# Delta rule of a hybrid streaming layer: Lrep in two transfers, another order on DVE and GpSimd, other PSUM banks, a smaller correction of X

### What does this kernel compute?

```
S_t = e^{g_t} S_{t-1} + beta_t k_t (v_t - e^{g_t} S_{t-1}^T k_t)^T,   o_t = S_t^T q_t / sqrt(128)
```

### Which lines change?

The diff does five things in `delta_rule`.

1. The one transfer that fills Lrep becomes two: rows 0 to 7 of each block, then rows 8 to 15, with a semaphore each. The substitution waits for the first before row 1 and for the second before row 8. The wait of `bounce` for an earlier broadcast goes by the second.
2. POOL's `on` also waits for sq2 of chunk c+2, the last coefficient.
3. On DVE the order is now: rows 8 to 10, qe, norms, rows 11 to 15, coefficients.
4. In PHASES, dS stands before G. The order of PE's instructions stays; only pairs change: in a middle slot dS takes the pair that kT had, X that of dS (it waits for S instead of L), G that of qS (it waits for qe), and P4_ that of G (it waits for L).
5. The correction X5_ (two groups of four heads, 128 x 128) becomes X5, on the 64 x 64 corner of X, one bank; it is the only part of X that Y6 reads afterwards. DVE adds it with one instruction on 64 partitions instead of two on 128.

```diff
-        blocks_out, blocks_in = s.sem("blocks_out"), s.sem("blocks_in")
+        blocks_out, blocks_in = s.sem("blocks_out"), [s.sem(f"blocks_in{u}") for u in range(2)]
...
-        PHASES = ["kS", "qT", "kT", "qS", "y", "D", "G", "dS", "Ay", "oT", "X", ... "Y5_", "X5_", "A", "P6", "aT", "Y6"]
+        PHASES = ["kS", "qT", "kT", "qS", "y", "D", "dS", "G", "Ay", "oT", "X", ... "Y5_", "X5", "A", "P6", "aT", "Y6"]
...
                 if c >= 2:
-                    sp.wait_ge(blocks_in, 16 * (c - 1))
+                    sp.wait_ge(blocks_in[1], 16 * (c - 1))
...
-                sp.dma_start(Lrep[:], blocks_d[c % 2].rearrange("b i h k -> b (i h k)")[:, None, :]
-                             .to_broadcast([NB, BASE, BASE * HEADS * BASE])).then_inc(blocks_in, 16)
+                n = BASE // 2
+                for u in range(2):
+                    rows = slice(n * u, n * u + n)
+                    sp.dma_start(Lrep[:, rows], blocks_d[c % 2, :, rows].rearrange("b i h k -> b (i h k)")[:, None, :]
+                                 .to_broadcast([NB, BASE, n * HEADS * BASE])).then_inc(blocks_in[u], 16)
...
                     if live(c + 1):
                         DVE.wait(pool, c + 1, f"x{BASE - 1}")
+                    if live(c + 2):
+                        DVE.wait(pool, c + 2, "sq2")
                     POOL.done(pool.tensor_tensor(o[:, (c - 1) % 2], o[:, (c - 1) % 2], orr[:, :, None].to_broadcast(full), ALU.mult), c - 1, "on")
...
                 for i in rows:
+                    if i % (BASE // 2) == (1 if i < BASE // 2 else 0):
+                        dve.wait_ge(blocks_in[2 * i // BASE], 16 * (c + 1))
                     if i == 1:
-                        dve.wait_ge(blocks_in, 16 * (c + 1))
                         ACTS.wait(dve, c - 1, "Yx")
...
                 if live(c + 1):
-                    substitute(c + 1, range(BASE // 2, BASE - 2))
+                    substitute(c + 1, range(BASE // 2, BASE // 2 + 3))
+                if live(c):
+                    PE.wait(dve, c - 2, "oT1")
+                    for g in G2:
+                        PE.wait(dve, c, f"qS{g}")
+                        DVE.done(dve.tensor_tensor(o[:, c % 2, half(g)], bank(at("qS", c, g)), wide(eg, c, g), ALU.mult), c, f"qe{g}")
                 if live(c + 2):
                     norms(c + 2)
                 if live(c + 1):
-                    substitute(c + 1, range(BASE - 2, BASE))
-                if live(c):
-                    PE.wait(dve, c - 2, "oT1")
-                    for g in G2:
-                        PE.wait(dve, c, f"qS{g}")
-                        DVE.done(dve.tensor_tensor(o[:, c % 2, half(g)], bank(at("qS", c, g)), wide(eg, c, g), ALU.mult), c, f"qe{g}")
+                    substitute(c + 1, range(BASE // 2 + 3, BASE))
...
-                    add(c + 1, "X5_", X, "X4_")
+                    PE.wait(dve, c + 1, "X5")
+                    own(c + 1, "X4_1")
+                    DVE.done(dve.tensor_tensor(X[0:64, :, 0:64], X[0:64, :, 0:64],
+                                               B[at("X5", c + 1, 0)][0:64, :].rearrange("p (h n) -> p h n", n=64), ALU.add), c + 1, "X5")
...
-                    for g in G2:
-                        heads("X5_", m, pc, X, g)
+                    corner("X5", m, pc[0:64, :, 0:64], X[0:64, :, 0:64])
```

More of the change, by code:

```diff
@@ L559, in delta_rule @@
                     early=two("qT", "kT", "D", "G"),
-                    solve=two("X", "P4_", "Y4_", "X4_", "P5_", "vT", "Y5_", "X5_", "A") + ["P6"] + two("aT") + ["Y6"],
+                    solve=two("X", "P4_", "Y4_", "X4_", "P5_", "vT", "Y5_") + ["X5"] + two("A") + ["P6"] + two("aT") + ["Y6"],
                     state=two("kS", "qS", "y", "dS", "Ay"), tail=two("oT"))
@@ L568, in delta_rule @@
                      base=[f"{w}{i}" for i in range(1, BASE) for w in ("m", "x")],
-                     solve=two("Y4_", "X4_", "Y5_", "X5_", "aI"),
+                     solve=two("Y4_", "X4_", "Y5_") + ["X5"] + two("aI"),
                      state=two("R", "qe", "S", "o") + ["var0", "var"], scale=["orr"], tail=two("mix"))
@@ L591, in delta_rule @@
         PAIRS = 4
-        PHASES = ["kS", "qT", "kT", "qS", "y", "D", "G", "dS", "Ay", "oT", "X", "P4_", "Y4_", "X4_", "P5_", "vT", "Y5_", "X5_", "A", "P6", "aT", "Y6"]
+        PHASES = ["kS", "qT", "kT", "qS", "y", "D", "dS", "G", "Ay", "oT", "X", "P4_", "Y4_", "X4_", "P5_", "vT", "Y5_", "X5", "A", "P6", "aT", "Y6"]
         LAG = {"qT": 2, "kT": 2, "D": 2, "G": 2, "kS": 0, "qS": 0, "y": 0, "dS": 0, "Ay": 0, "oT": -1}
         FREED = {"qT": (ACTS, "sqq"), "kT": (ACTS, "kd"), "D": (ACTS, "dL"), "G": (DVE, "L"), "X": (ACTS, "X"), "P4_": (ACTS, "P4_"),
-                 "Y4_": (DVE, "Y4_"), "X4_": (DVE, "X4_"), "P5_": (ACTS, "P5_"), "Y5_": (DVE, "Y5_"), "X5_": (DVE, "X5_"),
+                 "Y4_": (DVE, "Y4_"), "X4_": (DVE, "X4_"), "P5_": (ACTS, "P5_"), "Y5_": (DVE, "Y5_"), "X5": (DVE, "X5"),
                  "P6": (ACTS, "P6"), "Y6": (ACTS, "Y6"), "A": (DVE, "aI"), "vT": (ACTS, "vb"), "aT": (ACTS, "aT"), "kS": (DVE, "R"),
@@ L797, in slot @@
                     evacuate(c + 1, "X", X)
-                    PE.wait(act, c, "X5_1")
+                    PE.wait(act, c, "X5")
                     evacuate(c + 1, "P4_", pc)
@@ L905, in slot @@
                 if live(c + 1):
-                    substitute(c + 1, range(BASE // 2, BASE - 2))
-                if live(c + 2):
-                    norms(c + 2)
-                if live(c + 1):
-                    substitute(c + 1, range(BASE - 2, BASE))
+                    substitute(c + 1, range(BASE // 2, BASE // 2 + 3))
                 if live(c):
@@ L915, in slot @@
                         DVE.done(dve.tensor_tensor(o[:, c % 2, half(g)], bank(at("qS", c, g)), wide(eg, c, g), ALU.mult), c, f"qe{g}")
+                if live(c + 2):
+                    norms(c + 2)
+                if live(c + 1):
+                    substitute(c + 1, range(BASE // 2 + 3, BASE))
                 if live(c + 2):
@@ L970, in free @@
                     ledger, name = FREED[before[0]]
-                    single = before[0] in ("P6", "Y6")
+                    single = before[0] in ("X5", "P6", "Y6")
                     if not (single and g == 1):
@@ L1065, in slot @@
                     act(m, "P6")
-                    dve(m, "X5_1")
+                    dve(m, "X5")
                     corner("Y6", m, X[0:64, :, 0:64], p6)
```

### Where does the old version spend its time?

One profiled execution on the slowest core, in us unless ns is written; L12 is line 12 of the kernel. 1 busy time (PEld: TensorE's weight loads), 2 busy tenths in 40 slices (PEclk: granted clock), 3 DMA queues, 4 the chain that ended last, 5 costly groups with the idle time before them and its releaser, 6 DMA issues. The chain is left out here.

```text
span 2594.9 us, 37040 instructions
## 1 busy us (share of the span) xinstructions
PE 2348.9 (91%) x15280; PEld 2253.8 (87%) x15280; DVE 1103.4 (43%) x1743; ACT 747.9 (29%) x1860; POOL 463.2 (18%) x287
## 2 busy tenths in 40 slices
PE   6899999999999999994687878598999995999997
PEld 5899999999999999994577878497888875999997
DVE  3321354555554111111567776463544442334343
ACT  4111111111111111113355554323434332333343
POOL 0111121222222111112334443110000000111111
PEclk8999999999999999997789899798999997999999
DMA  4222122222222222213434432533222217758564
GB/s 159 70 74 74 50 75 75 74 63 69 66 74 74 74 75 74 68 48 93 79 72 111 86 71 61 171 124 105 68 58 82 63 42 244 245 145 252 150 184 129
DMA packets 328557, 257.72 MB, mean 99 GB/s; under 512 B 32533, under 2 KB 308326, under 8 KB 323942
## 3 DMA queue, kind: packets, MB, share of 16 engines
q1 hardware_dynamic: 300582, 219.33, 30.3%
q10 hardware_dynamic: 27808, 36.03, 3.8%
HBM read 192.42 MB, written 62.91 MB: 98 GB/s over the span
## 5 line engine op out<-in xcount | busy, mean ns | idle before, releaser
L457 PE MATMUL proj_acc<-proj_hn_hi,proj_w_hi 128*128 128x352 f32 (+1 forms) x2352 | 762.5, 324 | 7.0 <-DVE proj_hn_lo L338 6.1
L457 PE MATMUL proj_acc<-proj_hn_lo,proj_w_hi 128*128 128x352 f32 (+1 forms) x2352 | 754.9, 321 | 0.0
L457 PE MATMUL proj_acc<-proj_hn_hi,proj_w_lo 128*128 128x352 f32 (+1 forms) x2352 | 754.7, 321 | 0.0
L457 PEld LDWEIGHTS proj_acc<-proj_hn_hi,proj_w_hi 128*128 128x128 f32 (+1 forms) x2352 | 439.9, 187 | 8.7 <-issue 6.7
L457 PEld LDWEIGHTS proj_acc<-proj_hn_lo,proj_w_hi 128*128 128x128 f32 (+1 forms) x2352 | 440.8, 187 | 0.6
L457 PEld LDWEIGHTS proj_acc<-proj_hn_hi,proj_w_lo 128*128 128x128 f32 (+1 forms) x2352 | 439.6, 187 | 0.8
L2063 PE MATMUL mixo_acc<-mixo_m_hi,mixo_w_hi 128*128 128x384 f32 (+1 forms) x768 | 253.9, 331 | 30.8 <-DMA mixo_m_lo<-scratch_mix 20.9
L218 POOL TENSOR_TENSOR proj_w_raw<-proj_w_raw,all_cols 128x2048 f32<-128x2048 f32 (+1 forms) x49 | 175.6, 3584 | 418.9 <-DMA proj_w_raw<-in_w_in 418.9
L2063 PE MATMUL mixo_acc<-mixo_m_hi,mixo_w_lo 128*128 128x384 f32 (+1 forms) x768 | 249.2, 325 | 0.0
L2063 PE MATMUL mixo_acc<-mixo_m_lo,mixo_w_hi 128*128 128x384 f32 (+1 forms) x768 | 249.2, 324 | 0.0
L369 DVE TENSOR_TENSOR proj_act_out<-proj_acc,proj_rstd_b 128x352 f32<-128x352 f32 (+1 forms) x75 | 39.1, 524 | 364.5 <-PE proj_acc L457 353.4
(11 more groups left out here) (285 smaller groups left out, 3631.5 us busy)
## 6 DMA issues: line engine op xcount, KB each, us to landing
proj_w_raw<-in_w_in SPq DMA_DIRECT2D x48, 1024.0 KB, 5.7
mixo_w_raw<-in_w_out SPq DMA_DIRECT2D x48, 1024.0 KB, 6.1
scratch_qkv<-proj_act_out ACTq DMA_DIRECT2D x24, 529.5 KB, 2.8
gdn_qkv<-scratch_qkv SPq DMA_DIRECT2D x8, 1536.0 KB, 8.3
gdn_Lrep<-scratch_blocks SPq DMA_DIRECT2D x9, 1024.0 KB
scratch_gate<-proj_act_out ACTq DMA_DIRECT2D x16, 528.0 KB, 2.7
mixo_y<-in_x_prompt SPq DMA_DIRECT2D x8, 1024.0 KB, 8.8
out_y_prompt<-mixo_y SPq DMA_DIRECT2D x8, 1024.0 KB, 5.2
```

Source lines behind the costliest of these rows:

```text
L457: last = pe.matmul(acc[b][c][0:n, 0:NW], w[:, b, k, 0:n], h[:, k, cut(c)], start=(k == 0 and i == 0), stop=(k == KT - 1 and i == 2))
```

### How long did it take before?

| | |
|---|---|
| Median of 3 runs | 2594.51 us (2593.32 to 2595.74) |
| Profiled execution | 2596.67 us, span 2594.9 us |
| PE busy | 2348.9 us, 91% of the span |
| DVE / ACT / POOL busy | 1103.4 / 747.9 / 463.2 us |
| Mean granted clock of PE | 0.956 |

### Faster or slower?

The edit saved 2.9% of the run time.

The changed kernel took 2518.82 us in the median of four runs (2516.51 to 2519.24), against 2593.91 us for the kernel before on the same chips: a ratio of 0.9711, 95% interval 0.9694 to 0.9728. The forecast was 2520 us. The profiled execution took 2518.46 us, 78.2 less than the one shown of before; 74.8 were forecast.

What follows compares the result with a forecast made beforehand. A loop of waits over DVE and the broadcast into Lrep was taken to set the slot; 70.7 us less between first and ninth landing, 4.6 less behind, first landing 0.5 later, together 74.8, gave 2520 us, range 2504 to 2548.

Steps and rivals of the forecast that it cites:

- block loop: DVE and broadcast into Lrep: one turn 23.13 us on DVE plus 19.85 on the DMA path sets the old slot.
- d: Broadcast into Lrep: second half lands later than the whole did, by 1.5 us, bounds 0 and 4.4.
- PE as the next bound: PE in a middle slot: 35.1 us busy, less 2.4 for the low clock and 0.8 for the corner, leaves 31.9.
- Coefficients: DVE's five coefficient instructions: 1.05 us instead of 7.9 once POOL's on waits for sq2.
- Second half to L: From the second half of Lrep to L: 6.2 us to x15 plus 5.7 over ACT, 11.9 us.
- Two halves: Lrep's halves land one after the other, 5.9 us apart, so rows 1 to 7 and R leave the loop.
- What is queued behind the wait: POOL's queue: C5, the two growths and Sd move with on; on starts only about 1 us after the power.
- Banks: PE's bank pairs: X no longer waits for L; G behind qe and P4 behind L cost nothing.
- (a): Rival at the broadcast: both halves land together, rows 1 to 7 and R stay in the loop; 45 us less gained, 2565; 7%.
- (c): Rival at the broadcast: packets cost by number, second half 11.9 us later at nine landings; 2615, slower; 3%.
- (b): Rival on DVE: POOL's power blocks rows 11 to 15, x15 2.9 us later in eight slots; 2543; 4%.
- (d): Rival: another wait holds the slot at 36 us or more, 8 x 3 us less gained; 2544; 6%.

Runs made afterwards that it cites:

- undo_halves: Changed kernel with one transfer into Lrep and one wait ahead of row 1, as before; 2568.16 us, ratio 0.9903.
- both_mends: Changed kernel with the padding memset ahead of POOL's power, and POOL's sq2 wait also ahead of C5 in the two first slots; 2501.49 us, ratio 0.9643.
- undo_banks: Changed kernel with dS behind G in the order of the banks, as before; 2525.47 us, ratio 0.9736.
- halves_alone: Kernel before with only the two half transfers into Lrep and their waits; 2567.9 us, ratio 0.9898.
- undo_pool_wait: Changed kernel with GpSimd's scaling no longer waiting for sq2; 2539.25 us, ratio 0.9795.

### Why was the prediction right, point by point?

**The time** was right, 2518.8 against 2520, and so was the mechanism in its main line: a block loop over the broadcast set the slot before, and PE's own work sets it now. But d was mis-sized, the first slots were taken for ones with the new wait, and the memset's delay was not seen. Against the forecast these are about -2.7 and -6.8, +1.0 and +5.4 us, and that they nearly cancel is luck. A third loop close behind the two was missing.

- **PE as the next bound** was forecast at 31.9 us; the slots measure 31.95. The 2.4 us that I gave the low clock came out right, and the clock is at 1.00.
- **Coefficients**: forecast 1.05 us, measured 0.85.
- **Second half to L**: forecast 11.95 us. Row 8 to L takes 11.65 in undo_halves, where the block loop sets the slot, and 12.3 to 13.0 in the changed kernel's middle slots, where S waits 0.6 us for PE in the one shown.
- **Two halves**: forecast that they come one after the other, 5.9 us apart. They are 5.5 to 5.7 apart where row 8 waits, and at most 5.2 in six other slots of the changed kernel, where row 1 waits and row 8, 5.2 us later, does not. So the sign named as right, a wait for the DMA before row 8 and not before row 1, came only in the first slot. Rows 1 to 7 and R fill the time between the halves, and the two ways to row 8 are nearly equal in length: in the one middle slot of both_mends where row 8 waits, it waits 0.20 us. PE, which never waits in the changed kernel's middle slots, is slower than either. That eight engines do it in order is argued from the gate's rows; no run varied the number of engines.
- **d, the later landing of the second half**, was forecast as 1.5 us and is the term of the sum that failed. The second half lands 19.2 us after L in the slot of both_mends above, and 18.8 in the first slot of the changed kernel (1220.50 to 1239.32), where the whole took 19.85 and 20.98. So d is -0.7 and -2.2. In the changed kernel's other slots, the slow one aside, row 8 starts 18.0 to 19.6 us after L without waiting, so the second half was there by then. The mix transfers did not delay it, or the flow of the two together is quicker than that of one; this stays open. With d below zero the block loop is shorter than PE's, and five slots took about 32 us instead of 33.3: this gave back 6.8 us, and 2.7 at the first landing.
- **The first slots**: I took the wait for all of them; the diff puts it where chunk c-1 lives. From the second half to L there are 13.8 and 15.8 us in the first two, where 10.65 and 11.95 were forecast. The second slot took 34.5 us where 33.3 were forecast; the first came out at 31.8 against 32.0 only because d was smaller.
- **What is queued behind the wait**: the prediction named C5, the growths and Sd behind `on`, and missed the memset, the one step of POOL that SP waits for, and with it L's own blocks behind it in SP's queue. That cost 5.4 us against the forecast (38.7 us from row 8 to row 8, where 33.3 were forecast).
- **From the second half of the ninth block to the last k'S** (1504.02 to 1529.85) there are 25.8 us, as forecast.
- **Banks**: costed at nothing behind the loop. In the full change they are worth 6.7 us (undo_banks), since with the other parts in place the third loop would set the slot at 33.05 us. That X would wait for Yx, or oT for `on`, did not come in the middle slots: PE never waits there. Behind the ninth landing oT waits 1.90 us for `on`, as it did before (1.78).
- **Rivals**: (a) falls by the 5.5 us between the landings and by the first half, there 12.9 to 14.4 us after L (16.0 in the slow slot); (c) by the 19.2. (b) falls as well: rows 11 to 15 ran in the 2.90 us of the power, each multiply in its usual 0.24 to 0.28 us. The rule of the Trainium skill (SBUF — State Buffer, Who interferes with whom) held for the scaling, the mask and the growths and not for this power. The first part is seen in the kernel before, where four of the five coefficients take 1.74 to 2.28 us beside them. (d), another wait that holds the slot, had 6%. It does not hold the changed kernel's slots, but it is near: it shows at 41.2 us in halves_alone, 36.9 in undo_pool_wait and 33.05 in undo_banks. The wait and the banks together bring it under PE's 31.95.

### What carries over to other kernels?

Before a wait is moved or added on one engine, write down every step behind it in that engine's queue that another engine's queue waits for, the rare ones too (a memset that is issued once), and what stands behind those: the memset cost 6 us here and 7 in a kernel with only the wait changed. Work out each loop of waits through a stage and not only the longest: a bank order that is worth nothing alone (ratio 1.0007) was worth 11 us once another loop was shortened. A time that comes out as expected does not show its cause: in undo_pool_wait it did, and the wait for the DMA that should have made it was absent at five of six landings. If small VectorE instructions take as long as the GpSimd instruction beside them, put GpSimd's large work behind them, in the first slots too.

### What did the runs show of the hardware?

Splitting one broadcast of 1 MB into two of 512 KB, with rows of 4 KB instead of 8, did not make the second end later than the one had: 19.2 us after L against 19.85, in loops of different speed. The granted clock fell behind a short wait in the second slot. PE stood idle for 2.5 us there. The two groups behind had a mean granted clock of 0.79 and 0.62 (1284.07 to 1286.5, 1286.5 to 1289.6), so part of each ran at 1.2 instead of 2.4 GHz, and took 2.49 and 3.17 us where they take 1.95 and 2.02 in other slots:

```profile
1284.07 2.49 PE L990 MATMUL gdn_b<-gdn_Y,gdn_C 128*128 128x128 f32 x16 [2.51 <-DVE gdn_S L928]
1286.47 3.17 PE L990 MATMUL gdn_b<-gdn_pc,gdn_X 128*128 128x128 f32 x16
```

Behind a wait of 1.9 us after the ninth landing they kept 1.95 and 2.02, at a granted clock of 1.00.
